# Tap sums and products of v through PSUM in a streaming encoder step, v staged in five buffers, first keys loaded before the states

### What is the reference?

```python
u = rmsnorm(x, norm_w) @ w_in                     # 640 x 4096
x_in, z = u[..., :2048], u[..., 2048:]
xc = silu(causal_conv(x_in, buf, conv_w, conv_b)) # 4 taps
q, k = headwise(xc, w_q), headwise(xc, w_k)       # blocks of 4 channels
v = headwise(x_in, w_v)
g = q @ wg[:2048] + k @ wg[2048:4096] + v @ wg[4096:] + b_gates
# 4 heads of 512 channels, chunked recurrence with a 512x512 state C per head and stream
h, C, n, m = mlstm_scan(q, k / sqrt(512), v, ig, log_sigmoid(fg), C0, n0, m0)
y = (norm(h) * outnorm_w + skip * xc) * silu(z)
x = x + y @ w_out
```

### What does the change do?

The convolution's prompt part accumulates in a PSUM bank in place of SBUF (the streams' 128 columns stay in SBUF). ScalarE makes the products of v: for a head's first tile straight into the sum in SBUF, else as halves of 320 columns into two PSUM banks, which VectorE adds to the sum. v leaves through five buffers in place of three. `part_b` has four buffers in place of two. The first head's keys are loaded at the last tile, ahead of the states. In the heads, transposes of keys use the banks in another order and wait for fewer copies, and several operations change places. Layout in SBUF moves accordingly.

```diff
-        later_turns = [pair_bank[0], pair_bank[1], bank[0], bank[1], bank[2]]
+        later_turns = [pair_bank[0], bank[0], bank[1], bank[2], pair_bank[1]]
+        acc_p, v_part = bank[0], [bank[1][:, 0:HALF], bank[2][:, 0:HALF]]
@@ SBUF
-        acc = [take(T) for _ in range(2)]
+        acc_s = [take(P) for _ in range(2)]
-        v_tok = [take(HD) for _ in range(VS)]
+        v_tok = [take(HD) for _ in range(TT)]
-        part_b = [arena[:, row_at + n * T:row_at + (n + 1) * T] for n in range(2)]
+        part_b = [arena[:, row_at + n * T:row_at + (n + 1) * T] for n in range(4)]
@@ sync
+                if n == NI - 1:
+                    load_k(0)
...
-            load_k(0)
             load_v(0)
@@ tensor, turn_values
-                pe.wait_ge(v_done, NI // HEADS * (h + 1))
+                pe.wait_ge(v_done, values_added(KH * h + KH - 1))
...
+                    if t == 0:
+                        pe.wait_ge(xc_ready, KH * (h + 1))
@@ tensor, turn_keys
                     if h:
-                        pe.wait_ge(pc_out, KH * h)
+                        pe.wait_ge(pc_out, KH * h - 1)
...
-                    if h and m >= 2:
-                        pe.wait_ge(upd_done, 4 * (STEPS * h - 1) - 5 + m)
+                    if h and m == NP:
+                        pe.wait_ge(pc_out, KH * h)
+                    elif h and m:
+                        pe.wait_ge(upd_done, 4 * (STEPS * h - 1) - 4 + m)
@@ tensor, first head
-            for t in range(2):
-                scores(0, t)
+            scores(0, 0)
             turn_keys(0, range(3))
+            scores(0, 1)
@@ scalar, stage_a
-                op = nc.scalar.activation(acc[s][:, 0:SEQ], xin[s][:, 0:SEQ], ACT.Identity, scale=w0, bias=b0)
+                op = nc.scalar.activation(acc_p[:, :], xin[s][:, 0:SEQ], ACT.Identity, scale=w0, bias=b0)
...
+                def weigh_values(outs):
+                    if i == 0 and head and outs[0] == 0:
+                        act.wait_ge(v_turned, (TT + 1) * head)
+                    for out in outs:
+                        w = wv_c[:, n, out:out + 1]
+                        if i == 0:
+                            op = nc.scalar.activation(v_acc[:, out, :], xin[s][:, HIST:X_END], ACT.Copy, scale=w)
+                            op.then_inc(v_mixed, c.up(v_mixed))
+                            continue
+                        for a in range(2):
+                            m = v_added(n, out, a)
+                            if m > 2:
+                                act.wait_ge(v_done, m - 2)
+                            x = xin[s][:, HIST + a * HALF:HIST + (a + 1) * HALF]
+                            nc.scalar.activation(v_part[a], x, ACT.Copy, scale=w).then_inc(v_mixed, c.up(v_mixed))
+                if i:
+                    weigh_values([0])
                 act.wait_ge(conv_done, c.next(conv_done))
-                nc.scalar.activation(xc[:, n, :], acc[s], ACT.Silu).then_inc(xc_ready, c.up(xc_ready))
+                op = nc.scalar.activation(xc[:, n, 0:SEQ], acc_p[:, :], ACT.Silu)
+                op.then_inc(act_own, c.up(act_own))
+                nc.scalar.activation(xc[:, n, SEQ:T], acc_s[s], ACT.Silu).then_inc(xc_ready, c.up(xc_ready))
+                act.wait_ge(act_own, c.all(act_own))
                 act.wait_ge(xc_ready, n + 1)
+                weigh_values(range(1 if i else 0, KH))
@@ scalar, heads
-                keep_c(h, 0)
                 next_keys(h, 0)
+                keep_c(h, 0)
@@ vector, values
                 for out in outs:
-                    w = wv_c[:, n, out:out + 1]
-                    if n % KH == 0:
-                        op = v.tensor_scalar(v_acc[:, out, :], x, w, None, ALU.mult)
-                    else:
-                        op = v.scalar_tensor_tensor(v_acc[:, out, :], x, w, v_acc[:, out, :], ALU.mult, ALU.add)
+                    for a in range(2):
+                        dve.wait_ge(v_mixed, c.next(v_mixed))
...
+                        part = v_acc[:, out, a * HALF:(a + 1) * HALF]
+                        v.tensor_tensor(part, part, v_part[a], ALU.add).then_inc(v_done, c.up(v_done))
@@ vector, stage_a: no sums of v before the taps; one after them, two between the middle sums, one behind
-                values(n, [0, 1])
...
-                    a0, a1 = acc[s][:, 0:SEQ], own_tiles(acc[s][:, SEQ:T])
+                    a0, a1 = acc_p[:, :], own_tiles(acc_s[s])
...
+                    values(n, [0])
                     middle_sums(n, 1 - s)    
                     values(n, [3])
@@ vector and gpsimd, heads: the last head's stream part comes later
+                statistics(h, 2)
+                statistics(h, 3)
                 if h:
                     add_skip(h - 1, slice(SEQ, T), NP)
-                statistics(h, 2)
-                statistics(h, 3)
@@
-                if h:
-                    gated(h - 1, slice(SEQ, T), 2)
                 add_k(h, 1)
                 inverse_root(h, 2)
-                add_k(h, 2)
                 inverse_root(h, 3)
+                add_k(h, 2)
                 add_k(h, 3)
+                if h:
+                    gated(h - 1, slice(SEQ, T), 2)
```

More of the change, by code:

```diff
@@ L60 @@
 SLOTS = 4
-VS = 3
 CS = 4
@@ L249, in program @@
         names = """const_in ones_ready squares root normed tap0 conv_done xc_ready gates_read tail_kept
-            vs_ready v_done v_turned zs_ready stage_left softplus exp_args exp_rows sel_ready cols_ready misc_in
+            vs_ready v_done v_mixed v_turned zs_ready stage_left softplus exp_args exp_rows sel_ready cols_ready misc_in
             hk_in hv_in hz_in qm_ready kw_ready kwsum_ready
@@ L258, in program @@
         (const_in, ones_ready, squares, root, normed, tap0, conv_done, xc_ready, gates_read, tail_kept,
-         vs_ready, v_done, v_turned, zs_ready, stage_left, softplus, exp_args, exp_rows, sel_ready, cols_ready, misc_in,
+         vs_ready, v_done, v_mixed, v_turned, zs_ready, stage_left, softplus, exp_args, exp_rows, sel_ready, cols_ready, misc_in,
          hk_in, hv_in, hz_in, qm_ready, kw_ready, kwsum_ready,
@@ L268, in program @@
         w_in = [sem(f"weights_in{n}") for n in range(SLOTS)]
-        v_out = [sem(f"v_out{n}") for n in range(VS)]
-        k_out = sem("k_out")
+        v_out, k_out = sem("v_out"), sem("k_out")
         z_out, cp_out = ([sem(f"{n}{s}") for s in range(2)] for n in ("z_out", "prompt_c_out"))
@@ L299, in program @@
         xst = [x[:, HIST + SEQ:X_END] for x in xin]
-        acc = [take(T) for _ in range(2)]
+        acc_s = [take(P) for _ in range(2)]
+        v_acc = take(KH, T)
+        part_a = [take(T) for _ in range(4)]
         zs = [take(T) for _ in range(2)]
-        v_acc = take(KH, T)
         k_acc = take(KH, T)
-        v_tok = [take(HD) for _ in range(VS)]
-        part_a = [take(T) for _ in range(4)]
+        v_tok = [take(HD) for _ in range(TT)]
         q_part = rstd[:, 0:KH * P].rearrange("p (a b) -> p a b", a=KH)
@@ L316, in program @@
         q_t = take(KH, P)
+        kc = take(KH, T)
         kh = take(KH, TT, P)
@@ L321, in program @@
         zh = take(KH, T)
-        kc = take(KH, T)
+        h_t = take(KH, T)
         h_at = top[0]
-        h_t = take(KH, T)
         pt = take(DW)
@@ L332, in program @@
         ptsum = take(SEQ)
-        gate_rows = ptsum[:, 0:HALF]
         q_new = ptsum.rearrange("p (a b) -> p a b", a=KH)
@@ L345, in program @@
         rowc = take(R_N)
-        part_b = [arena[:, row_at + n * T:row_at + (n + 1) * T] for n in range(2)]
-        assert 2 * T <= R_N
+        part_b = [arena[:, row_at + n * T:row_at + (n + 1) * T] for n in range(4)]
         m_row = take(T)
@@ L351, in program @@
         wisel = take(P)
+        assert row_at + len(part_b) * T <= top[0]
         decsel = shaped(kwsum[:, 0, 0:HEADS * STREAMS], (HEADS, STREAMS))
@@ L366, in program @@
         assert top[0] <= c_at, top[0]
-        top[0] = h_at
-        fx = take(T)
+        fx, gate_rows = h_t[:, 0, :], h_t[:, 1, 0:HALF]
         top[0] = kz_at
@@ L478, in scratch_written @@
         def scratch_written(eng):
-            for n, written in enumerate(v_out):
-                eng.wait_ge(written, 16 * len(range(n, HEADS * TT, len(v_out))))
+            eng.wait_ge(v_out, 16 * HEADS * TT)
             eng.wait_ge(k_out, 16 * HEADS)
@@ L495, in program, with v_added, values_added @@
         KEYS_A = k_adds(NI - 1)
+        def v_added(n, out, a=1):
+            head, i = divmod(n, KH)
+            return 2 * KH * ((KH - 1) * head + i - 1) + 2 * out + a + 1
+        def values_added(n):
+            return v_added(n, KH - 1) if n % KH else v_added(n - 1, KH - 1) if n else 0
         def keys_added(h):
@@ L561, in load_weight, with chunks, load_k @@
                 sp.dma_start(ring[:, s], i["stream"][n]).then_inc(w_in[s], c.up(w_in[s], 16))
+            def chunks(dram, h, part):
+                return dram[h * KH:(h + 1) * KH, :, part].rearrange("c p n -> p c n")
+            def load_k(h):
+                if h:
```

(82 more changed lines are left out.)

### What did one profiled run look like?

The page is one execution under the profiler, slowest core; times in us unless marked ns, Lnnn a source line. Parts: engine busy times, 40 slices in busy tenths (PEclk is TensorE's granted clock), DMA queues, the critical chain, the costliest instruction groups (busy, mean ns, idle before and its releaser), DMA issues.

```text
span 1074.8 us, 11431 instructions
## 1 busy us (share of the span) xinstructions
PE 1003.9 (93%) x4180; PEld 628.9 (59%) x4180; DVE 614.3 (57%) x1050; ACT 358.7 (33%) x677; POOL 466.8 (43%) x404
## 2 busy tenths in 40 slices
PE   7888998989975899999999999999999999999998
PEld 5665765656644335353453677777766666665665
DVE  6995795894943758586785542325335444434224
ACT  3333544534353363552632000010123243233221
POOL 1776785985750575766731235411161303020110
PEclk9998999998987799999999999999999999999999
DMA  6213224224246397998989722222211102023202
GB/s 259 84 52 149 103 91 162 79 76 150 103 146 266 122 407 292 397 342 320 374 284 374 292 76 79 79 78 78 91 62 43 44 37 81 9 108 110 91 26 98
DMA packets 43464, 164.21 MB, mean 153 GB/s; under 512 B 4933, under 2 KB 6089, under 8 KB 34449
## 3 DMA queue, kind: packets, MB, share of 16 engines
q1 hardware_dynamic: 43408, 163.49, 40.8%
HBM read 106.25 MB, written 57.23 MB: 152 GB/s over the span
## 4 chain that ended last, share of the span: by engine, by line
PE 55%; DVE 7%; DMA 3%; POOL 2%; ACT 1%; issue 1%; SPq 0%; POOLq 0%; ACTq 0%
PE work_a L736 6%; PE work_b L1267 5%; PE work_b L736 5%; PE bank L1142 5%; PE work_b L1351 4%; PE work_a L1058 4%; PE work_a L953 3%; PE work_b L1142 2%; DVE arena L2212 2%; PE bank L1025 2%; PE work_b L1010 2%; DMA out_p_c<-arena 2%; PE work_a L1337 2%; PE bank L1312 2%; PE work_a L1297 1%; PE bank L1464 1%
## 5 line engine op out<-in xcount | busy, mean ns | idle before, releaser
L2601 POOL TENSOR_TENSOR arena<-arena 128x640 f32<-128x640 f32 x96 | 152.9, 1608 | 50.4 <-ACT arena L1503 47.8
L2212 DVE SCALAR_TENSOR_TENSOR arena<-arena,bank 128x512 f32<-128x512 f32 x128 | 87.0, 742 | 56.8 <-PE bank L1025 56.8
L845 PE MATMUL work_a<-arena 128*128 128x320 f32 x224 | 66.8, 442 | 6.6 <-DVE arena L1958 3.7
L1058 PE MATMUL work_a<-arena 128*128 128x512 f32 x128 | 66.7, 635 | 4.9 <-ACT arena L1646 4.9
L2774 POOL COPY arena<-arena 32x640 f32<-32x640 f32 x20 | 16.9, 844 | 123.1 <-ACT arena L1775 116.9
L1999 DVE SCALAR_TENSOR_TENSOR arena<-arena 128x640 f32<-128x640 f32 x48 | 68.6, 1451 | 0.4
L845 PE MATMUL work_a<-arena,ring 128*128 128x320 f32 x224 | 65.2, 434 | 0.0
L845 PE MATMUL work_b<-arena 128*128 128x320 f32 x224 | 62.7, 432 | 0.0
L2028 DVE SCALAR_TENSOR_TENSOR arena<-arena,vec 128x512 f32<-128x512 f32 x48 | 59.4, 1237 | 1.7 <-ACT arena L1525 0.6
L736 PE MATMUL work_a<-arena,ring 128*128 128x320 f32 x192 | 54.2, 441 | 6.3 <-DMA ring<-in_stream 6.3
L845 PEld LDWEIGHTS work_a<-arena 128*128 128x128 f32 x224 | 43.2, 194 | 26.2 <-DVE arena L1958 5.1
(11 more groups left out here) (348 smaller groups left out, 2039.1 us busy)
## 6 DMA issues: line engine op xcount, KB each, us to landing
ring<-in_stream SPq DMA_DIRECT2D x66, 512.0 KB, 3.3
arena<-in_c SPq DMA_DIRECT2D x32, 1024.0 KB, 8.7
out_s_c<-arena SPq DMA_DIRECT2D x32, 1024.0 KB, 5.9
arena<-in_keys SPq DMA_DIRECT2D x8, 664.0 KB, 4.0
z_scratch<-arena SPq DMA_DIRECT2D x16, 320.0 KB, 2.2
v_scratch<-arena SPq DMA_DIRECT2D x20, 256.0 KB, 2.0
k_scratch<-arena SPq DMA_DIRECT2D x4, 1280.0 KB, 5.6
arena<-k_scratch SPq DMA_DIRECT2D x4, 1280.0 KB, 11.8
```

The lines of the kernel that those rows point to most:

```text
L845: last = mm(quarter[q], weights[:, k, :], tokens_of[:, k, :], start=fresh and k == 0, stop=k == KH - 1, skip_group_check=True)
L1058: last = mm(pair_bank[q % 2], kh[:, q, t, :], vh[:, t, :], start=t == 0, stop=t == NP - 1)
L2212: op = v.scalar_tensor_tensor(ct[s % CS][:, g, :], ct[s % CS][:, g, :], decb[:, h, b:b + 1], bank[g][:, :], ALU.mult, ALU.add)
L2601: op = g.tensor_tensor(dst, dst, parts[(adds[0] - adds[1]) % len(parts)], ALU.add)
```

### How long did it take before?

| what | value |
| --- | --- |
| time, median of 3 runs | 1076.83 us (1075.65 to 1077.75) |
| profiled execution, its own time | 1076.58 us |
| its span in the trace | 1074.8 us |
| granted TensorE clock, mean | 0.973 |
| busy: TensorE, VectorE | 1003.9 us (93%), 614.3 us (57%) |
| busy: GpSimd, ScalarE | 466.8 us (43%), 358.7 us (33%) |
| 139 to 164 us: TensorE, VectorE, GpSimd busy | 24.94, 24.32, 21.90 us of 25 |
| 320 to 360 us: TensorE busy | 25.0 us of 40 |
| ScalarE's copy of 128x320 from PSUM (L1537) | 424 ns |
| one tile between head ends (139.84 to 156.34 us, TensorE) | about 16.3 us |

### What happened to the run time?

Change in run time: -2.6%.

The kernel after takes 1049.36 us (median of 4 runs, 1045.98 to 1051.09), against 1076.3 us before (also the median of 4): a ratio of 0.9744, 95% interval 0.9717 to 0.9771. The profiled execution took 1051.09 us by its own time, its span is 1049.3 us, the mean granted clock 0.981.

A forecast was written before the change was run, and what follows sets the result against it. The prediction took TensorE to set the tile stage's pace, held up at head ends by VectorE's SBUF to SBUF work. Gains of 14.5 + 9 + 1.5 = 25 us gave 1051.8 us, range 1041 to 1062.

The forecast's parts named there:

- sum of 25 us: Whole kernel: 14.5 us from the tile stage, 9 from the early keys and 1.5 between heads, giving 1051.8 us.
- VectorE bounds the head ends: At each head's last tile, transposes of v wait for VectorE's last sum, 19.6 us in four waits.
- Two thirds of VectorE's work in the tile stage: Tile stage: SBUF to SBUF work, 1.41 us for a 640-wide sum of v, 1.26 us for a 512-wide tap.
- VectorE drops from 16 to about 10 us a tile: Tile stage: VectorE's work per tile falls from 16 to about 10 us, under TensorE's 16.3.
- The tile stage gives 14.5 us: Tile stage: 3.2 us from three head ends each, 0.8 us each for half clock, 2.5 us from the start.
- nothing at the last tile: Last tile of the tile stage: no gain, since products still follow the SiLU there.
- 2.5 us from the start: Start of the kernel, where TensorE waits 2.9 us for VectorE's token mixes: 2.5 us gained.
- The half clock costs 0.8 us at each of three head ends: Head ends: the half clock that follows TensorE's idle time, 0.8 us each.
- The new way of the products of v: Tile stage: a sum becomes two halves, about 1.0 us; its product moves to ScalarE, two 0.42 us operations.
- The feared way to a slower kernel: Tiles: ScalarE and VectorE alternate on half banks, 1.3 us a half, 18.3 us a tile; 1094 us, slower given 0.04.
- The early keys give 9 us: Behind the tile stage: TensorE waits 9.5 us for the first keys; loaded early, 9 us should come through.
- Between heads 1.5 us are gained: Between heads: TensorE waits 5.0 us for ScalarE's copies of prompt states; part of the transposes gets free, 1.5 us.

### Why was the prediction right, and where it missed?

The forecast was 1051.8 us in a range of 1041 to 1062; the kernel takes 1049.4. Its sum of 25 us is near the 27 measured, but that closeness is in part luck: two of its terms were off by 12 and 14 us in opposite directions. By the traces the tile stage is 26.8 us shorter (311.5 to 284.7), the stage boundary 11.2 us (41.6 to 30.4), and the heads 12.5 us longer (236.3 to 248.8; in three other runs whose heads had the same code they took 243.5 to 244.7 us).

**The main cause of the faster time is the convolution's sum in PSUM.** With the tap sums in PSUM and the products of v left as they were, the kernel took 1048.8 us, as much as with the whole change (1049.4); with the tap sums put back into SBUF and all else of the change in place it took 1082.6 us, more than the 1077.0 of the kernel before measured beside it. Both keep the five buffers for v, which were not tried alone: they are not enough for the gain, but a share in it is not excluded. The mechanism is in VectorE's operation lengths. A 512-wide tap with both tensors in SBUF took 0.75 us in the mean where no GpSimd tensor operation ran beside it (19 of 48 in the trace of before) and 1.56 us where one did (29 of 48), 26 of them ending 0.55 us behind GpSimd's; with the sum in PSUM it takes 0.75 us either way (26 and 22 of 48 after). The streams' tap, still in SBUF, fell from 0.82 to 0.52 us in the mean as well, and GpSimd's own adds from 1.75 to 1.50 us, since fewer operations meet. The six taps of a tile form a chain, SiLU, keys and the later sums stand behind it, and TensorE behind those at each head's end: its waits there for VectorE fell from 19.6 to 5.5 us. The Trainium skill, SBUF — State Buffer, section "SBUF: two separate sides", says that VectorE and GpSimd share a pair of ports, held by one of them for a whole instruction, where VectorE reads two inputs from SBUF and GpSimd reads SBUF too; the traces agree, with 0.75 us against 1.56 us, and with 0.75 us for the tap that reads only one operand from SBUF.

Step by step:

- *VectorE bounds the head ends and GpSimd's work makes its SBUF operations long; a tap falls to 0.75 us.* Right, 0.753 us measured.
- *Two thirds of VectorE's work in the tile stage, sums of v and 512-wide taps, are SBUF to SBUF.* The two were 116.7 of 203.1 us between 60 and 320 us, 57%. With the streams' taps (35.1 us) and each head's first products, all that works from SBUF alone was 161.8 us, 80%. The streams' taps stood in no term, and they fell as well.
- *VectorE drops from 16 to about 10 us a tile.* Too low for the tiles between head ends: 18.8 us busy of the 26 from 125 to 151 us are 11.8 in a tile of 16.3. That is still under TensorE's pace, which was busy for all 26.
- *The tile stage gives 14.5 us (3.2 us at each of three head ends and 0.8 us for the half clock, nothing at the last tile, 2.5 us from the start).* This is the term that was mis-sized: 26.8 us. The second and third heads took 8.2 and 6.7 us less in place of 4.0 each, and everything up to the first head's end 10.1 us less in place of 6.5. "Nothing at the last tile" was nearly right: 5.5 us of waiting remain there, and the last head gave 1.3 us. TensorE was idle for 16.0 us less (30.9 to 14.9) and busy for 10.8 us less (280.6 to 269.8) with the same matmuls. Of the idle time the head ends gave 9.0 us, near the 9.6 of the sum: the waits for VectorE fell by 14.1 us, and 5.1 us of waits for ScalarE's copies came up. The start did not give its 2.5 us where the sum had it, since the wait for the token mixes stayed (2.9 to 2.8 us). What the sum left out are TensorE's waits for VectorE inside the tiles, 6.0 us before and 0.7 after (3.0 us of them in one wait early in the stage), a wait of 2.2 us for VectorE ahead of the gates' products, 0.8 after, and most of the shorter busy time.
- *The half clock costs 0.8 us at each of three head ends, 2.4 us.* Too little. With TensorE's waits at the four head ends of the kernel before filled by matmuls that nobody reads, so that the clock stayed at 1.0 there, the kernel took 1073.0 us in place of 1077.1: 4.1 us. TensorE's own busy time fell by 6.9 us there, but it waited 2.8 us more, most of it for ScalarE's copies. In the change TensorE's time at half clock in the tile stage fell from 22.0 to 2.8 us of busy time, half of which difference is 9.6 us, near the 10.8 us by which it was busy less. How much of these 10.8 us reached the kernel's time through the clock alone is not shown; the filled waits bring 4.1.
- *The new way of the products of v is part of the gain.* Missed in its attribution: without it the time is the same, 1048.8 us. It brought 6 us by the first head's end and lost 3.5 of them again from the third head's end on, by the start times in the two traces; the 3 us that are left do not show in the end, since the heads of that run, with the same code, were 5 us shorter (243.7 against 248.8). The feared way to a slower kernel, ScalarE and VectorE taking turns at 1.3 us a half, did not come: in a row of six, ScalarE needs 3.16 us, 0.53 a half. But with the taps in SBUF the new way was no help either: that tile stage took 322.5 us, 11 more than before. The cause of these 11 us is open. It may be the order, in which VectorE no longer has sums of v to do while it waits for z's product, or the single SBUF buffer for the sum in place of two: VectorE stood idle for 7.5 us ahead of its taps, waiting for ScalarE, where it was idle for 1.0 us before.
- *The early keys give 9 us.* Right: the boundary gave 11.2, and with the keys loaded behind the states again and the first two scores ahead of the transposes the kernel took 1060.4 us, 11.1 more.
- *Between heads 1.5 us are gained.* Wrong in sign, by a step that was left out: the change also moves the gating of the last head's stream part behind the key sums on GpSimd. The load of z into the shared buffer waits for that gating, and it stands on SyncE's queue ahead of the state stores and loads. SyncE waited 29.0 us for it in three waits (6.5 us before), then 47.3 us for stores that it had issued late (7.0 before), and TensorE 8.0 us for states, with further half clock behind those waits. With the gating, VectorE's sum ahead of it and the order of one key sum and one inverse root put back in their old place, and nothing else, the heads took 234.9 us in place of 248.8 (243.5 to 244.7 in the three other runs), and the kernel 1040.8 us, just below the forecast range. These heads are 1.4 us shorter than the 236.3 of the kernel before, so the term itself was about right. The three moves were not told apart; that it is the gating is read from SyncE's wait for it. A rival, that the state transfers themselves had become the limit, falls with that.

### What carries over to other kernels?

Where VectorE and GpSimd both work from SBUF, compare the shortest and the mean length of each VectorE operation. Here a gap of 0.75 to 1.26 us was time that a sum in PSUM gave back. It counted in the chain of dependent taps; the sums of v had a gap too (0.87 us at the least, 1.41 in the mean) and more busy time, but moving them to PSUM as well did not make the kernel faster. For each operation that a change moves back, look up which in-order DMA queue waits for it and what stands behind that wait. And check a sum of terms against the stretches of the trace one by one, since a total near the forecast can hide two errors of its own size.

### What did the runs show of the hardware?

- A tap of 128 columns on VectorE with both tensors in SBUF, 0.34 us alone, took 1.23 us in the mean where it met an operation of GpSimd (24 of 48 before), and one of 512 columns went from 0.75 to 1.56 us: about 0.9 and 0.8 us lost, so that the small operation lost more for its size.
- The profile counts this waiting as part of the operation, so VectorE looks busy in it. Such a tap ended 0.15 us (128 columns) or 0.55 us (512 columns) after GpSimd's operation.
- A float32 matmul of 320 columns stands in the trace as two passes of 0.27 us at the full clock: sixteen of them in a row took 8.78 us.
- TensorE's granted clock fell to half in an empty wait of 4.8 us at a head's end (at 169.6 us, in a wait that ended at 169.9), and stayed at full when the wait was filled with 4.4 us of matmuls.
